# Query left unnormalised in a DeltaNet step, its squares added to those of the outputs, the key's sum of squares from two fp32r parts

## The edit

q keeps its values after SiLU. Its sum of squares, scaled by P * EPS ** 0.5 before squaring, is added to the squares of both heads' outputs ahead of the output norm, whose constant is now EPS * EPS * P. k's squares are split into a high and a low fp32r part, and one accumulated pair of fp32r products with ones takes the place of the f32 product. VectorE then normalises k alone. The product of `NT` with the decays and that of q with its decays (`qdec`) are made by GpSimd and no longer by VectorE. The cuts below leave out the allocations and the semaphores.

```diff
 (gpsimd)
-            pool.memset(bias_c[:, 1:2], float(np.log(QS))).then_inc(consts_set, 1)
+            pool.memset(bias_c[:, 1:2], EPS * EPS * P).then_inc(consts_set, 1)
...
                 pool.wait_ge(et_exp, 3 * g + 1)
+                pool.wait_ge(bst_ready, g + 1)
+                pool.tensor_tensor(NT[:, :, :], NT[:, :, :], ET[:, :, :], ALU.mult).then_inc(decay_ready, 1)
                 after(pool, seq_pe, 7 * (g - 1) + 6)
                 pool.tensor_tensor(intraT[:, :, :], ET[:, :, :], bc(incl, 1, 4), ALU.mult).then_inc(incl_ready, 1)
...
+            def decayed_queries(G):
+
+                pool.wait_ge(et_exp, 3 * G + 3)
+                pool.tensor_tensor(qdec[:, :, :], bc(qk[:, 0, P:2 * P], 1, 2), egR[:, :, :], ALU.mult).then_inc(qdec_ready, 1)
...
                             decode_pads(G)
+                            decayed_queries(G)
 (scalar)
-                nc.scalar.activation(qk_sq[:, :, :], qk[:, :, :], ACT.Square).then_inc(sq_ready, 1)
+                nc.scalar.activation(qk_sq[:, 0, :], qk[:, 1, :], ACT.Square).then_inc(sq_ready, 1)
+                act.wait_ge(sq_ready, 3 * g + 1)
+                nc.scalar.activation(k_hl[:, 0, :], qk_sq[:, 0, :], ACT.Copy).then_inc(sq_ready, 1)
...
-                    for i in range(2):
-                        nc.scalar.activation(qk_sq[:, i, :], B[i][:, 0:T], ACT.Ln, bias=bias_c[:, 0:1]
-                                             ).then_inc(rn_ln, 1)
-                    act.wait_ge(rn_ln, 2 * g + 2)
-                    nc.scalar.activation(qk_sq[:, 0, :], qk_sq[:, 0, :], ACT.Exp, bias=bias_c[:, 1:2], scale=-0.5
-                                         ).then_inc(rn_ready, 1)
-                    nc.scalar.activation(qk_sq[:, 1, :], qk_sq[:, 1, :], ACT.Exp, scale=-0.5).then_inc(rn_ready, 1)
+                    nc.scalar.activation(qk_sq[:, 0, :], B[0][:, 0:T], ACT.Ln, bias=bias_c[:, 0:1]).then_inc(rn_ln, 1)
+                    act.wait_ge(rn_ln, g + 1)
+                    nc.scalar.activation(qk_sq[:, 0, :], qk_sq[:, 0, :], ACT.Exp, scale=-0.5).then_inc(rn_ready, 1)
...
+                elif n == 13:
+                    after(act, on_added, G)
+                    nc.scalar.activation(q_sq[:, :], qk[:, 0, :], ACT.Square, scale=float(P * EPS ** 0.5)).then_inc(q_sq_ready, 1)
...
-                        nc.scalar.activation(sqn[:, i, :], B[i][:, 0:T], ACT.Ln, bias=bias_c[:, 0:1],
+                        nc.scalar.activation(sqn[:, i, :], B[i][:, 0:T], ACT.Ln, bias=bias_c[:, 1:2],
 (tensor)
-                    pe.wait_ge(rn_ln, 2 * min(G + 1, GROUPS - 1) + 2)
+                    pe.wait_ge(rn_ln, min(G + 1, GROUPS - 1) + 1)
+                    pe.wait_ge(on_added, G + 1)
                     for i in range(2):
                         m = nc.tensor.matmul(B[i][:, 0:T], ones, sqn[:, i, :], start=True, stop=True)
...
-                pe.wait_ge(sq_ready, g + 1)
+                pe.wait_ge(sq_ready, 3 * g + 3)
...
-                for i in range(2):
-                    m = nc.tensor.matmul(B[i][:, 0:T], ones, qk_sq[:, i, :], start=True, stop=True)
-                m.then_inc(ss_ready, 1)
+                nc.tensor.matmul(B[0][:, 0:T], ones_r[:, :], k_hl[:, 0, :], start=True, stop=False)
+                nc.tensor.matmul(B[0][:, 0:T], ones_r[:, :], k_hl[:, 1, :], start=False, stop=True
+                                 ).then_inc(ss_ready, 1)
 (vector)
+                elif n == 20:
+                    dve.wait_ge(sq_ready, 3 * g + 2)
+                    tt(k_hl[:, 1, :], qk_sq[:, 0, :], k_hl[:, 0, :].bitcast(F32), ALU.subtract).then_inc(sq_ready, 1)
                 elif n == 23:
-                    dve.wait_ge(rn_ready, 2 * g + 2)
-                    tt(qk[:, :, :], qk[:, :, :], qk_sq[:, :, :], ALU.mult).then_inc(qn_ready, 1)
-                    dve.wait_ge(bst_ready, g + 1)
-                    dve.wait_ge(et_exp, 3 * g + 1)
-                    tt(NT[:, :, :], NT[:, :, :], ET[:, :, :], ALU.mult).then_inc(decay_ready, 1)
+                    dve.wait_ge(rn_ready, g + 1)
+                    tt(qk[:, 1, :], qk[:, 1, :], qk_sq[:, 0, :], ALU.mult).then_inc(qn_ready, 1)
...
-                    dve.wait_ge(qn_ready, G + 1)
-                    dve.wait_ge(et_exp, 3 * G + 3)
-                    tt(qdec[:, :, :], bc(qk[:, 0, P:2 * P], 1, 2), egR[:, :, :], ALU.mult).then_inc(qdec_ready, 1)
...
                 elif n in (21, 22, 23):
+                    if n == 21:
+                        dve.wait_ge(on_sq, G + 1)
+                        dve.wait_ge(q_sq_ready, G + 1)
+                        tt(sqn[:, :, :], sqn[:, :, :], bc(q_sq[:, :], 1, 2), ALU.add).then_inc(on_added, 1)
                     for i in ((0, 1), (2,), (3,))[n - 21]:
                         dve.wait_ge(outer_pe, 4 * G + (i + 1))
```

More of the change, by code:

```diff
@@ L196, in yoco_step @@
                 zs = st_("zs", [P, 2, T])
-                qk_sq = st_("qk_sq", [P, 2, T])
+                qk_sq = st_("qk_sq", [P, 1, T])
                 ktok = st_("ktok", [P, 2, P])
@@ L226, in yoco_step @@
                 kq_rows = st_("kq_rows", [P, 2, P])
+                q_sq = st_("q_sq", [P, T])
+                ones_r = st_("ones_r", [P, P], F32R)
+                k_hl = st_("k_hl", [P, 2, T], F32R)
                 kv_pad = st_("kv_pad", [P, 3, 96])
@@ L351, in yoco_step @@
         sq_ready = sem("sq_ready")
+        q_sq_ready = sem("q_sq_ready")
+        on_added = sem("on_added")
         ss_ready = sem("ss_ready")
@@ L1535, in _ @@
             split_hi(act, first_chunk(0))
+            act.wait_ge(masks_in_s, 16)
+            nc.scalar.activation(ones_r[:, :], ones, ACT.Copy).then_inc(aux_copied, 1)
             act.wait_ge(consts_set, 2)
@@ L2084, in early @@
             def early(g, G):
-                pe.wait_ge(sq_ready, g + 1)
+                pe.wait_ge(sq_ready, 3 * g + 3)
+                if G is None:
+                    pe.wait_ge(aux_copied, 3)
                 if G is not None:
@@ L2460, in first_turn @@
                     else:
-                        for n in (10, 11, 12, 13, 23):
+                        for n in (10, 11, 12, 13, 20, 23):
                             early(0, n)
```

## The computation

```python
q = jnp.repeat(l2_normalize(q) * DN_HEAD_DIM ** -0.5, rep, axis=2)   # x * rsqrt(sum(x*x) + EPS)
k = jnp.repeat(l2_normalize(k), rep, axis=2)
...
diff = gc[..., :, None] - gc[..., None, :]
decay = jnp.where(incl, jnp.exp(jnp.where(incl, diff, 0.0)), 0.0)
a_mat = jnp.where(strict, jnp.einsum('bhnid,bhnjd->bhnij', kb, k) * decay, 0.0)
...
v_new = u_n - w_n @ S
o_n = q_n @ S + intra_n @ v_new      # the outputs are linear in q
...
o = rms_norm(o, gnorm) * jax.nn.silu(z)   # o * rsqrt(mean(o*o) + EPS) * gnorm
```

## Where the time went without the edit

| | before |
|---|---|
| time, median of 3 runs | 2900.3 us (2898.73 to 2900.67) |
| profiled execution, time / span | 2902.53 us / 2900.7 us |
| TensorE busy (PE) | 2873.7 us (99%), 25543 instructions |
| VectorE busy (DVE) | 1796.5 us (62%) |
| ScalarE busy (ACT) | 1418.9 us (49%) |
| GpSimd busy (POOL) | 194.3 us (7%) |
| granted TensorE clock, mean | 0.997 |
| 450 to 650 us: PE, DVE, ACT, POOL busy | 198.93, 161.66, 121.62, 44.52 us of 200 |

### One profiled run, no edit

How to read it: one execution, slowest core, us unless ns; L and a number is a source line. 1 busy time by engine, 2 the same in 40 slices (tenths; PEclk the granted TensorE clock), 3 DMA queues, 4 the chain that set the end, 5 groups by cost and what they waited for, 6 DMA issues and landing times.

```text
span 2900.7 us, 68883 instructions
## 1 busy us (share of the span) xinstructions
PE 2873.7 (99%) x25543; PEld 2797.9 (96%) x25543; DVE 1796.5 (62%) x2868; ACT 1418.9 (49%) x2139; POOL 194.3 (7%) x301
## 2 busy tenths in 40 slices
PE   8999999999999999999999999999999999999999
PEld 7899999999999999999999999998999999999999
DVE  6778788788786455555555444577555555554444
ACT  6656566566564444444444433566444444444443
POOL 0212222122120000000000000000000000000000
PEclk9999999999999999999999999999999999999999
DMA  7665656656555555555555555743455555555544
GB/s 217 176 185 177 190 170 188 185 157 188 176 174 185 194 187 181 178 179 180 181 181 178 180 180 182 219 153 130 165 179 181 180 178 178 179 181 182 178 179 146
DMA packets 521090, 518.97 MB, mean 179 GB/s; under 512 B 32127, under 2 KB 444200, under 8 KB 520664
## 3 DMA queue, kind: packets, MB, share of 16 engines
q1 hardware_dynamic: 519150, 510.34, 55.9%
q0 software_dynamic: 1152, 5.58, 0.6%
q10 hardware_dynamic: 594, 0.25, 0.0%
HBM read 492.12 MB, written 32.82 MB: 181 GB/s over the span
## 4 chain that ended last, share of the span: by engine, by line
PE 67%; DVE 1%; ACT 1%; issue 0%; DMA 0%; DVEq 0%; ACTq 0%
PE bank L484 11%; PE bank L486 11%; PE bank L485 11%; PE upper L486 11%; PE upper L484 11%; PE upper L485 11%; PE upper L1013 0%; ACT w_hi L465 0%; PE upper L1037 0%; PE upper L1025 0%; DMA x_res<-x_spill 0%; DVE w_lo L472 0%; PE upper L1150 0%; PE upper L1014 0%; ACT scores L798 0%
## 5 line engine op out<-in xcount | busy, mean ns | idle before, releaser
L472 DVE TENSOR_TENSOR w_lo<-w_raw,w_hi 128x1024 fp32r<-128x1024 f32 x858 | 1050.0, 1224 | 931.8 <-ACT w_hi L465 929.0
L465 ACT ACTIVATE w_hi<-w_raw 128x1024 fp32r<-128x1024 f32 x858 | 908.9, 1059 | 1290.6 <-PE bank L486 763.1
L484 PE MATMUL bank<-h_hi,w_hi 128*128 128x264 f32 x3168 | 937.8, 296 | 3.7 <-DVE w_lo L472 3.3
L485 PE MATMUL bank<-h_lo,w_hi 128*128 128x264 f32 x3168 | 901.3, 285 | 0.0
L486 PE MATMUL bank<-h_hi,w_lo 128*128 128x264 f32 x3168 | 900.7, 284 | 0.0
L484 PEld LDWEIGHTS bank<-h_hi,w_hi 128*128 128x128 f32 x3168 | 598.4, 189 | 25.2 <-issue 12.1
L485 PEld LDWEIGHTS bank<-h_lo,w_hi 128*128 128x128 f32 x3168 | 599.4, 189 | 1.3
L486 PEld LDWEIGHTS bank<-h_hi,w_lo 128*128 128x128 f32 x3168 | 598.0, 189 | 0.0
L484 PE MATMUL upper<-h_hi,w_hi 128*128 128x264 f32 x1456 | 415.3, 285 | 0.0
L486 PE MATMUL upper<-h_hi,w_lo 128*128 128x264 f32 x1456 | 414.2, 284 | 0.0
L485 PE MATMUL upper<-h_lo,w_hi 128*128 128x264 f32 x1456 | 413.5, 284 | 0.0
(11 more groups left out here) (429 smaller groups left out, 4062.5 us busy)
## 6 DMA issues: line engine op xcount, KB each, us to landing
w_raw<-in_w_gate_up_dram SPq DMA_DIRECT2D x704, 256.0 KB, 2.9
w_raw<-in_w_in_a_dram SPq DMA_DIRECT2D x388, 256.0 KB, 3.2
w_raw<-in_w_down_dram SPq DMA_DIRECT2D x352, 256.0 KB, 2.9
w_raw<-in_w_out_a_dram SPq DMA_DIRECT2D x128, 256.0 KB, 3.1
s_dec<-in_state_delta_dram SPq DMA_DIRECT2D x32, 512.0 KB, 5.4
out_dram<-s_dec SPq DMA_DIRECT2D x32, 512.0 KB, 4.9
w_raw<-in_w_q_b_dram SPq DMA_DIRECT2D x64, 256.0 KB, 3.1
w_raw<-in_w_o_b_dram SPq DMA_DIRECT2D x64, 256.0 KB, 2.9
```

What stands on the lines that cost most here:

```text
L465: nc.scalar.activation(w_hi[:, s % SPL, :], w_raw[:, s, :], ACT.Copy).then_inc(hi_ready, 1)
L472: ops.tensor_tensor(w_lo[:, s % SPL, :], w_raw[:, s, :], w_hi[:, s % SPL, :].bitcast(F32), ALU.subtract).then_inc(lo_ready, 1)
L484: nc.tensor.matmul(bank[bk][:, 0:T], wh, xh, start=first, stop=False)
L485: nc.tensor.matmul(bank[bk][:, 0:T], wh, xl, start=False, stop=False)
```

## Measured

The edit cost 0.96% of the run time.

The changed kernel took 2927.96 us (median of 4 runs, 2927.39 to 2928.75) against 2900.0 us before: ratio 1.0096, 95% interval 1.0085 to 1.0108, or 28 us slower. The profiled execution took 2928.25 us, its span is 2926.4 us.

A forecast was written before the change was run, and what follows sets the result against it. The prediction took TensorE to bound the kernel in the DeltaNet turns, with almost no idle time. It summed 2900.3 + 13 (waits at the state updates, net of TensorE's saving) + 5 (GpSimd) to about 2918 us, range 2893 to 2934.

The forecast's parts named there:

- TensorE saves 0.65 us a turn by the fp32r sum: In k's sum of squares on TensorE: two fp32r products replace f32 ones, 0.65 us less in each of 16 groups, 10 us.
- The subtraction and the addition stand ahead of updates that TensorE waits for without slack: On VectorE ahead of the state updates: TensorE's third outer product waits, 0.85 us lost per turn, 13 us over 15 turns.
- The work that VectorE sheds elsewhere brings nothing: Half normalisation, decay product and decayed queries leave VectorE elsewhere in the turn, where it waits for TensorE anyway; no gain.
- GpSimd's second product costs 0 to 0.7 us a turn: A second GpSimd product just before the convolution tap's makes that stretch longer: 0 to 0.7 us a turn, about 5 us.

## Afterwards

### Why the prediction was right in direction and in one term, and short in the other

The forecast was 2918 us, 18 slower; measured were 2928, 28 slower. The main cause: at the end of a turn TensorE waits for VectorE, which has no idle time there, and the change made VectorE later there twice, by 0.89 and 0.95 us a turn on TensorE. About half of the loss is the product of `NT` with the decays on GpSimd: with that product alone put back on VectorE the kernel took 2913.3 us, and moving that product alone to GpSimd in the kernel before cost 15.7 us. The rest is the subtraction and the addition ahead of the state updates: moving the addition behind the first eight took 8 us off the changed kernel, and with the addition moved and both GpSimd products back on VectorE, leaving out the subtraction took off another 6 (2905.5 to 2899.4).

- TensorE saves 0.65 us a turn by the fp32r sum. The 0.65 is an estimate that no run shows by itself: the f32 products were put at 0.89 us, and an fp32r product started 0.12 to 0.23 us after the one ahead of it. Hardly any of it reached the end. With both GpSimd products back on VectorE, the addition moved and the subtraction left out, the kernel took 2899.4 us, the time before (2900.4): the third outer product started 0.71 to 0.72 us after the sum did in both, and 1.17 us after the first state update. The prediction had it so, taking the saving as time in which TensorE would stand.
- The subtraction and the addition stand ahead of updates that TensorE waits for without slack, 0.85 us a turn lost, 13 us in all: right in mechanism and nearly in size. The trace has 0.95 us a turn. With the NT product back on VectorE the kernel stayed 13.8 us over the one before, and its third outer product waited 1.1 us a turn for the updates. Moving the addition behind the first eight updates in the changed kernel cut this wait to 0.5 us and the time by 8 us.
- The work that VectorE sheds elsewhere brings nothing: borne out as far as the runs go. The kernel before with the NT product moved from VectorE to GpSimd became slower, not faster, and with the NT product back and the addition moved, putting the product of the decayed queries back on VectorE too took the kernel from 2913.0 to 2905.5 us. No run took either product from VectorE without giving it to GpSimd.
- GpSimd's second product costs 0 to 0.7 us a turn, about 5 us in all: this term was mis-sized. Put back, it gave 14.2 us (27.96 less 13.80, each over its own kernel before), about 0.95 us in each of 15 turns. The prediction allowed only for a longer stretch at the convolution tap. The trace shows instead that VectorE's next subtraction with two inputs in SBUF was held for a whole product, 1.40 us against 0.415, and TensorE's first outer products wait for that one. They started late at once, and the wait at the updates came on top of it.

In these rows the instruction that comes second waits for the whole of the other: the VectorE instruction that met a GpSimd product ended about 0.28 us after the product, and GpSimd's 128x512 product ended 1.15 us after the VectorE instruction it met. The Trainium skill, "SBUF — State Buffer", section "Who interferes with whom", says that a VectorE instruction with two inputs in SBUF contends with a GpSimd instruction that reads SBUF, that the port pair they share is an exclusive lock, and that the order of issue decides who blocks. By that rule this is what should happen; the trace agrees, with 1.40 us for a subtraction that takes 0.415 alone.

What stays open: how much the shorter sum saves on TensorE by itself, and in which order of VectorE's instructions it would pay. No run tried the subtraction in another place. The parts of the loss (14, 8 and 6 us) were measured in different kernels. That they come near 28 does not show that they simply add: with the NT product already back on VectorE and the decayed queries still on GpSimd, moving the addition gained nothing that can be measured (2913.3 to 2913.0 us).

### What to carry to other kernels

Before an engine is relieved, look at whether it stands just ahead of an instruction that the bounding engine waits for, and add nothing there; work shed elsewhere in the turn bought nothing here. An instruction moved to GpSimd is not free where it meets VectorE instructions that read two operands from SBUF: price it at its whole duration (1.05 us a turn here for a product of 1.27), on the first such instruction behind it that somebody waits for. A saving on the bounding engine is worth only the slack of what it waits for next.

### What the runs showed of the hardware

Not expected was how complete the hold-up between GpSimd and VectorE is, and that it moves with the schedule. The product of `NT` with the decays (128x512) took GpSimd at least 1.27 us, and 2.31 us where it waited for a weight split on VectorE; a VectorE subtraction of 32x256 went from 0.415 to 1.40 us beside one, and an addition of 128x256 from 0.38 to 0.86 us once other edits had shifted it onto GpSimd's product of the decayed queries. The latter cost 8.4 us of the time (13.5 us over the kernel before with that product on GpSimd, 5.1 with it on VectorE). It did not show in the changed kernel itself, where the addition kept its median of 0.38 us: in the turn looked at it began 0.37 us after the product had ended.
